# Sample attention inside the prompt heads, head sums in high and low parts, engines one head apart

### Which function is being tuned?

```python
def sb_attend(q, k, v, q_pos, k_pos, bias):
    z = einsum('bqhd,bkhd->bhqk', q, k) * SB_DH ** -0.5 + bias[None, :, None, None]
    valid = (k_pos[None, :] < q_pos[:, None])[None, None]
    log_stay = where(valid, log_sigmoid(-z), 0.0)
    after = cumsum(log_stay, axis=3, reverse=True) - log_stay
    w = where(valid, exp(log_sigmoid(z) + after), 0.0)
    return einsum('bhqk,bkhd->bqhd', w, v)
```

### What was edited?

The head sums take a high and a low fp32r copy of the softplus in place of the float32 tile, so each sum has two matmuls where it had one; VectorE makes the two copies. The diagonal mask is added by a matmul with the identity that opens the bank. The magnitude moves from VectorE to ScalarE. Three softplus tiles stand where two stood. Engines run a head at a time: while a head's sums are made, ScalarE and VectorE work on the softplus two heads on. Page logits are spread, one batch at a time, over the head loop; the sample's logits and softplus come in heads 5 and 6, its sums behind those of head 7, ahead of the last pair's output. The sample's value products use banks 2 and 7, and cached value pages land in other tiles.

```diff
+        Z_UNITS = [(0, 0, None), (0, 1, None), (0, 2, None), (1, 0, None), (1, 1, 0), (1, 2, 1), (2, 0, None),
+                   (None, None, 2), (2, 1, None), (2, 2, 3), (3, 0, None), (3, 1, None), (3, 2, 4),
+                   (None, None, 5), (None, None, 6), (None, None, 7)]
+        Z_STEP = [(6, 8), (8, 10), (10, 11), (11, 13), (13, 14), (14, 16), (16, 16), (16, 16)]
+        BATCH_UNIT = {b: n for n, (p, u, b) in enumerate(Z_UNITS) if b is not None}
+        PAIR_READY = {p: n + 1 for n, (p, u, b) in enumerate(Z_UNITS) if u == 2}
...
-            def prompt_z(p, u):
-
-                n = 3 * p + u
-                banks_ = ((0, 1), (2, 7))[n % 2]
-                k_, q_ = flat(proj[:, SK + p]), flat(proj[:, SQ + p])
+            def z_unit(n):
+
+                p, u, b = Z_UNITS[n]
+                banks_ = unit_banks(n)
                 if n >= 2:
                     pe.wait_ge(sig["z_out"], n - 1)
+                if p is not None:
+                    last = prompt_z(p, u, banks_)
+                if b is not None:
+                    if b == 0:
+                        pe.wait_ge(sig["setup_new"], 1)
+                    last = page_z(b, PS[:, banks_[0], 384:448])
+                last.then_inc(sig["z_full"], 1)
                 if u == 0:
                     blocks = [(j * P, j, j * P, (j + 1) * P) for j in range(4)]
+                    pe.wait_ge(sig["sum_r_made"], 1)
                 elif u == 1:
                     blocks = [(0, 0, P, SEQ)]
                 else:
                     blocks = [(0, 1, 2 * P, SEQ), (256, 2, 3 * P, SEQ)]
+                if u == 0:
+                    for hh in range(2):
+                        mm(PS[:, banks_[hh], :].rearrange("p (j q) -> p j q", j=4), ident_r,
+                           neg_r.unsqueeze(1).broadcast_to([P, 4, P]), start=True, stop=False)
                 for col, j, q0, q1 in blocks:
                     for hh in range(2):
                         r = slice(64 * hh, 64 * hh + 64)
                         last = mm(PS[:, banks_[hh], col:col + q1 - q0], k_[r, j * P:(j + 1) * P], q_[r, q0:q1],
-                                  start=True, stop=True)
-                for at_, b in unit_pages(p, u):
-                    last = page_z(b, PS[:, banks_[at_], 384:448])
-                last.then_inc(sig["z_full"], 1)
+                                  start=u > 0, stop=u > 0 or j == 3)
+                return last
...
 
             def prompt_sums(h):
 
-                s_ = sb_s[h % 2]
-                pe.wait_ge(sig["sp_ready"], h + 1)
+                parts = [sp_low[h % 3][:, a_:b_] for a_, b_ in ((0, 512), (512, 1280))]
+                pe.wait_ge(sig["sp_low_ready"], h + 1)
                 pe.wait_ge(sig["d_ready"], h)
-                mm(PS[:, 4, :], tri[:], s_[:, 0:512], start=True, stop=True)
-                mm(PS[:, 5, 0:384], tri[:], s_[:, 512:896], start=True, stop=False)
-                mm(PS[:, 5, 0:384], ones[:], s_[:, 128:512], start=False, stop=False)
-                mm(PS[:, 5, 128:384], ones[:], s_[:, 896:1152], start=False, stop=False)
-                mm(PS[:, 5, 256:384], ones[:], s_[:, 1152:1280], start=False, stop=True)
-                mm(PS[:, 6, 0:384], tri[:], s_[:, 896:1280], start=True, stop=False)
-                mm(PS[:, 6, 0:256], ones[:], s_[:, 256:512], start=False, stop=False)
-                mm(PS[:, 6, 128:256], ones[:], s_[:, 1152:1280], start=False, stop=False)
-                mm(PS[:, 6, 256:384], ones[:], s_[:, 384:512], start=False, stop=True).then_inc(sig["c_full"], 1)
+
+                def both(out, mask, at_, n, start=False, stop=False):
+                    for i, (diag, rest) in enumerate((sp_high[h % 2], parts)):
+                        src = diag[:, at_:at_ + n] if at_ < 512 else rest[:, at_ - 512:at_ - 512 + n]
+                        last = mm(out, mask, src, start=start and i == 0, stop=stop and i == 1)
+                    return last
+
+                both(PS[:, 4, :], tri_r, 0, 512, start=True, stop=True)
+                both(PS[:, 5, 0:384], tri_r, 512, 384, start=True)
+                both(PS[:, 5, 0:384], ones_r, 128, 384)
+                both(PS[:, 5, 128:384], ones_r, 896, 256)
+                both(PS[:, 5, 256:384], ones_r, 1152, 128, stop=True)
+                both(PS[:, 6, 0:384], tri_r, 896, 384, start=True)
+                both(PS[:, 6, 0:256], ones_r, 256, 256)
+                both(PS[:, 6, 128:256], ones_r, 1152, 128)
+                both(PS[:, 6, 256:384], ones_r, 384, 128, stop=True).then_inc(sig["c_full"], 1)
...
-            pairs = SB_HEADS // 2
-            for p, u in ((0, 0), (0, 1), (0, 2), (1, 0)):
-                prompt_z(p, u)
-            pe.wait_ge(sig["setup_new"], 1)
-            prompt_z(1, 1)
-            for p in range(pairs):
-                prompt_sums(2 * p)
-                if p + 1 < pairs:
-                    prompt_z(p + 1, 2)
-                if p:
-                    prompt_out(p - 1)
-                prompt_sums(2 * p + 1)
-                if p + 2 < pairs:
-                    prompt_z(p + 2, 0)
-                    prompt_z(p + 2, 1)
-            prompt_out(pairs - 1)
-
+            def sample_z():
+
+                for p in range(4):
+                    last = mm(PS[0:N_SAMPLE, 7, 0:256].rearrange("p (b k n) -> p k b n", b=DEC_BATCH, k=4)[:, p],
+                              flat(proj[:, SK + p])[:, SEQ:T], q_block[:, p], start=True, stop=True)
+                last.then_inc(sig["zs_full"], 1)
+
+            def sample_sums():
+
+                pe.wait_ge(sig["z_out"], len(Z_UNITS))
+                pe.wait_ge(sig["sp_ready"], SB_HEADS + 2)
+                new = slice(0, N_SAMPLE)
+                mm(PS[:, 0, :], tri[:], s_past, start=True, stop=False)
+                mm(PS[:, 0, 0:256], ones[:], s_past[:, 256:512], start=False, stop=False)
+                mm(PS[:, 0, 0:256], ones[new, :], s_new, start=False, stop=False)
+                mm(PS[:, 0, 256:512], ones[new, :], s_new, start=False, stop=True)
+                mm(PS[new, 1, 0:256], tri[new, new], s_new, start=True, stop=True).then_inc(sig["c_full"], 1)
+
+            for n in range(Z_STEP[0][0]):
+                z_unit(n)
+            for h in range(SB_HEADS):
+                prompt_sums(h)
+                if h == 7:
+                    sample_sums()
+                    prompt_out(3)
+                elif h % 2 == 0 and h:
+                    prompt_out(h // 2 - 1)
+                for n in range(*Z_STEP[h]):
+                    z_unit(n)
+                if h == 5:
+                    sample_z()
 
...
+            def soft_part(h):
+
+                act.wait_ge(sig["z_out"], PAIR_READY[h // 2])
+                if h >= 3:
+                    act.wait_ge(sig["c_full"], h - 2)
+                fn(sb_s[h % 3], sb_z[h % 6], ACT.Abs).then_inc(sig["abs_ready"], 1)
+                log_part(h, sb_s[h % 3])
+
             def weight(n, w_):
                 act.wait_ge(sig["d_ready"], n + 1)
                 fn(w_, w_, ACT.Exp).then_inc(sig["w_ready"], 1)
 
             pairs = SB_HEADS // 2
-            for u in range(3):
-                logits(0, u)
-            log_part(0, sb_s[0])
-            log_part(1, sb_s[1])
-            logits(1, 0)
-            logits(1, 1)
-            for p in range(pairs):
-                if p + 1 < pairs:
-                    logits(p + 1, 2)
-                weight(2 * p, sb_z[2 * p % 6])
-                if p == 1:
+            for n in range(3):
+                logits(n)
+            soft_part(0)
+            logits(3)
+            logits(4)
+            soft_part(1)
+            logits(5)
+            for h in range(SB_HEADS):
+                if h + 2 < SB_HEADS:
+                    soft_part(h + 2)
+                elif h == 6:
+                    log_part(SB_HEADS, s_past)
+                    log_part(SB_HEADS + 1, s_new)
+                weight(h, sb_z[h % 6])
+                if h == 2:
                     split(Step(-1), "out", None)
-                if p + 1 < pairs:
-                    log_part(2 * p + 2, sb_s[0])
-                weight(2 * p + 1, sb_z[(2 * p + 1) % 6])
-                if p + 2 < pairs:
-                    logits(p + 2, 0)
-                if p + 1 < pairs:
-                    log_part(2 * p + 3, sb_s[1])
-                if p + 2 < pairs:
-                    logits(p + 2, 1)
-
-
-            log_part(SB_HEADS, s_past)
-            log_part(SB_HEADS + 1, s_new)
+                for n in range(*Z_STEP[h]):
+                    logits(n)
             weight(SB_HEADS, w_past)
             weight(SB_HEADS + 1, w_new)
-
...
+            dve.wait_ge(sig["masks_made"], 2)
+            for dst, mask in ((ones_r, ones), (tri_r, tri), (ident_r, ident), (neg_r, neg_diag)):
+                ins = v.tensor_copy(dst, mask[:])
+            ins.then_inc(sig["sum_r_made"], 1)
...
-            def masked(p):
-
-                dve.wait_ge(sig["z_out"], 3 * p + 1)
-                for hh in range(2):
```

(170 more changed lines are left out.)

13 lines of the change are left out of this document (removed).

### What does the profiler show before the change?

One profiled execution on the slowest core, in us unless ns is written; L12 is line 12 of the kernel. 1 busy time (PEld: TensorE's weight loads), 2 busy tenths in 40 slices (PEclk: granted clock), 3 DMA queues, 4 the chain that ended last, 5 costly groups with the idle time before them and its releaser, 6 DMA issues.

```text
span 1321.3 us, 22578 instructions
## 1 busy us (share of the span) xinstructions
PE 1253.5 (95%) x9576; PEld 1191.6 (90%) x9576; DVE 599.3 (45%) x785; ACT 430.7 (33%) x555; POOL 94.9 (7%) x127
## 2 busy tenths in 40 slices
PE   6999999999999999999798789999999999999895
PEld 6999999999998999998566379999999999999794
DVE  5443422344436585553454262754341233433647
ACT  4322122222234333111563182432222222233534
POOL 7100000000010011120100001000000000001001
PEclk9999999999999999999889689899999999999898
DMA  5222222222132122130422132022222322124201
GB/s 197 91 69 95 71 96 88 96 95 83 41 122 92 49 78 67 51 116 17 156 87 79 63 113 96 1 80 80 87 72 96 103 89 95 59 74 151 69 1 68
DMA packets 40803, 110.16 MB, mean 83 GB/s; under 512 B 4962, under 2 KB 7026, under 8 KB 40610
## 3 DMA queue, kind: packets, MB, share of 16 engines
q1 hardware_dynamic: 38930, 103.13, 23.8%
q0 software_dynamic: 1232, 5.01, 1.1%
q10 hardware_dynamic: 576, 1.08, 0.2%
HBM read 103.57 MB, written 5.64 MB: 83 GB/s over the span
## 4 chain that ended last, share of the span: by engine, by line
PE 88%; ACT 5%; DVE 4%; issue 2%; DMA 1%; SPq 0%; ACTq 0%; DVEq 0%
PE PS L502 67%; PE PS L513 9%; PE PS L758 1%; PE PS L534 1%; ACT w_hi L1030 1%; DVE w_lo L1439 1%; PE PS L904 1%; PE PS L785 1%; PE PS L895 1%; DMA raw<-in_w_in 1%; PE PS L984 1%; PE PS L665 0%; PE PS L927 0%; PE PS L815 0%; PE PS L906 0%
## 5 line engine op out<-in xcount | busy, mean ns | idle before, releaser
L502 PE MATMUL PS<-a_hi,w_hi 128*128 128x272 f32 x1680 | 353.2, 292 | 12.4 <-DVE w_lo L1612 7.7
L502 PE MATMUL PS<-a_lo,w_hi 128*128 128x272 f32 x1680 | 349.9, 290 | 0.0
L502 PE MATMUL PS<-a_hi,w_lo 128*128 128x272 f32 x1680 | 348.0, 288 | 0.0
L502 PEld LDWEIGHTS PS<-a_hi,w_hi 128*128 128x128 f32 x1680 | 265.4, 190 | 17.2 <-issue 11.7
L1439 DVE TENSOR_TENSOR w_lo<-raw,w_hi 128x2048 fp32r<-128x2048 f32 (+3 forms) x95 | 182.9, 1925 | 202.8 <-ACT w_hi L1030 202.8
L502 PEld LDWEIGHTS PS<-a_lo,w_hi 128*128 128x128 f32 x1680 | 266.2, 190 | 0.0
L502 PEld LDWEIGHTS PS<-a_hi,w_lo 128*128 128x128 f32 x1680 | 265.9, 190 | 0.0
L1030 ACT ACTIVATE w_hi<-raw 128x2048 fp32r<-128x2048 f32 (+3 forms) x95 | 151.6, 1596 | 73.7 <-PE PS L502 63.6
L1133 ACT ACTIVATE work<-work 128x544 f32<-128x544 f32 x44 | 29.1, 661 | 326.6 <-DVE work L1537 326.6
L1537 DVE TENSOR_TENSOR work<-PS,rstd 128x544 f32<-128x544 f32 x43 | 31.2, 726 | 211.6 <-PE PS L502 202.7
L502 PE MATMUL PS<-h_hi,w_hi 128*128 128x272 f32 x584 | 121.0, 289 | 0.0
(11 more groups left out here) (388 smaller groups left out, 1577.2 us busy)
## 6 DMA issues: line engine op xcount, KB each, us to landing
raw<-in_f_in SPq DMA_DIRECT2D x86, 512.0 KB, 4.4
raw<-in_f_out SPq DMA_DIRECT2D x32, 384.0 KB, 3.4
raw<-in_f_out SPq DMA_DIRECT2D x32, 320.0 KB, 3.1
raw<-in_w_rest SPq DMA_DIRECT2D x40, 256.0 KB, 2.8
k_pages<-in_cache_sb_k SPq DMA_DIRECT2D x16, 256.0 KB, 2.8
raw<-in_w_out SPq DMA_DIRECT2D x8, 512.0 KB, 4.8
raw<-in_ple_w_gate SPq DMA_DIRECT2D x8, 512.0 KB, 4.3
x<-in_x SPq DMA_DIRECT2D x8, 272.0 KB, 7.1
```

Source lines behind the costliest of these rows:

```text
L502: last = mm(PS[0:width, 4 * quad + 2 * c + half, 0:HALF], wt[:, cols], act[:, k, half * HALF:(half + 1) * HALF], start=(k == 0 and n == 0) ...
```

### What were the times without the change?

| what | us |
|---|---|
| median of 3 runs (1320.59 to 1323.2) | 1321.71 |
| the profiled execution's own time | 1323.19 |
| its span in the profile | 1321.3 |
| TensorE busy in the span | 1253.5 |
| VectorE busy | 599.3 |
| ScalarE busy | 430.7 |
| GpSimd busy | 94.9 |

### What was expected?

The prediction took TensorE to pace the head loop and the lone sample chain to bound the tail, with the merge waiting for the sample outputs. 12 + 12 - 2 = 22 us saved gave 1300 us, range 1290 to 1311.

### What happened to the run time?

Run time went down by 2.4%.

The changed kernel takes 1291.86 us (median of 4 runs, 1287.5 to 1294.44) where the kernel before takes 1322.08 (4 runs, 1320.59 to 1323.2): a ratio of 0.9764, 95% interval 0.9744 to 0.9785, so 30.2 us less. The profiled execution took 1294.44 us; its span is 1292.5. In what follows a clock is the granted clock of TensorE in a stretch, as a share of full speed (1.00). One execution of the kernel before, taken beside the first three experiments, needed 1426.31 us at a mean clock of 0.81; it is left out of the medians and ratios.

A forecast was written before the change was run, and what follows sets the result against it.

The forecast's parts named there:

- 12 us of cheaper head sums: Head loop: sums in high and low parts replace float32 sums, 1.5 us net saved per head, 12 for eight.
- 12 us of a shorter tail: After the last head's sums: of the lone sample chain's 19.9 us before the value products about 8 remain, 12 saved.
- 2 us lost at the start: Ahead of the first sums: two more steps before they can begin cost about 2 us.
- the side: Whole kernel: faster, same or slower than before; faster was given 0.93, same 0.03, slower 0.04.
- TensorE sets the pace of the head loop: Head loop: in 22 us, two heads, TensorE is busy 21.57 us, VectorE needs 12.36 and ScalarE 12.58.
- The other side: Head loop: ScalarE and VectorE set 10.5 us a head, not 9.4; TensorE's clock drops; about 1325 us; slower 0.04.
- about even: VectorE in the head loop: loses mask and magnitude, gains high copy and low subtraction, with about no net change.

The follow-up runs named there:

- the first three experiments: The changed kernel with float32 head sums (1293.33 us), with the sample's logits, softplus and sums behind the last pair's output (1310.36 us), and with both (1314.12 us).

### Why was the prediction right in its sum and wrong in its terms?

The prediction gave 1300 us, 22 less than before, from 12 us of cheaper head sums, 12 us of a shorter tail and 2 us lost at the start, in a range of 1290 to 1311. Measured were 1291.86, 30.2 less: the side was right, the time lies near the lower end of the range, and two terms were mis-sized while one was left out. By putting parts back one after the other, the three are 18.5 us for the sample attention, 3.8 for the cheaper sums and 8.0 for the order of the engines. That the sum came out is in part luck: too much for one term was made up by too little for the others.

**Main cause: the sample attention no longer runs alone behind the heads.** With its logits, softplus and sums put back behind the last pair's output the kernel took 1310.36 us, 18.5 more. The prediction had the mechanism and gave it 12 us. The stretch from the last head's sums to the sample outputs went from 32.65 to 13.25 us, so 19.4 were won. Of the chain ahead of the value products the prediction left 8 us; 5.34 remain, a gain of 14.5. The other 4.9 it did not count at all: the value products, the same 64 matmuls with their gathering, went from 12.80 us at a granted clock of 0.61 to 7.91 at 1.00. TensorE now comes to them from 5.34 us in which it was busy throughout; before, it came from a chain in which it was busy 10.36 of 19.85 us. With the sample put back they took 12.84 us at 0.60, in the new banks and tiles: it is the clock.

**The step that failed: that TensorE sets the pace of the head loop, so that 12 us of cheaper sums become time.** The size of the saving in work was about right: at the full clock a head's sums take 2.71 us in two parts, and the kernel with float32 sums ran the second head's from 661.87 to 666.29, 4.42 us; 1.7 us a head against the 1.5 forecast, 13.7 for eight heads. But with float32 sums the changed kernel took 1293.33 us, only 1.5 more, and with the sample behind the loop the same step was worth 3.8. The loop, from first to last sums, was 64.31 us with TensorE busy throughout at a clock of 0.94; with the cheap sums it was 58.46, with 4.5 us idle and a clock of 0.85. So 5.9 us of the 13.7 were left in the loop.

The main wait has a name: the split of the output projection's first weights, 1.9 us of ScalarE and 2.3 of VectorE, stands inside the loop and holds back the low part of the fifth head, with TensorE idle 3.67 us. With that split ahead of the loop, where both engines wait anyway, the kernel took 1285.18 us and the loop 51.14 at a clock of 0.93. That loop is 13.2 us shorter than the one with float32 sums: with the wait gone, nearly the whole saving in work shows in the loop. The prediction leaned on a stretch of the kernel before in which TensorE was busy 21.57 of 22 us. That was true of float32 sums; it was read as if it would stay true once the busiest engine had less to do.

Not all that the loop won reached the time either. Of the two executions with a profile the one with cheap sums is 1.0 us longer: it lost 2.2 us ahead of the first sums and 4.6 behind the sample outputs (566.65 us against 562.03), in code that both kernels share. From 60 to 100 us behind the outputs its clock was 0.91, in the other 1.00. Whether the change brings that about or only these executions is not shown. The one execution of the changed kernel at a mean clock of 0.979 took 1287.5 us, 5.8 less than the median of 1293.33 with float32 sums, whose executions had 0.979 to 0.981.

On the price itself the Trainium skill, "FP8 and Floating Point Precision", section "TensorE Precision Notes", says that true float32 takes four passes through the array. The traces agree in direction: 4.42 us for 2560 columns is 1.73 ns a column, 2.71 for 5120 is 0.53, a factor of 3.3 with the many short products in it.

**The term left out: the order of the engines.** The prediction counted only a cost of 2 us at the start. With float32 sums and the sample behind the loop, so that the order, three softplus tiles, the mask on TensorE, the magnitude on ScalarE and the spread page logits are left, the kernel took 1314.12 us, 8.0 less than before, ratio 0.9947 (0.9929 to 0.9965). In that loop TensorE was busy 62.02 of 62.06 us at a clock of 0.97; in the kernel before 71.25 of 74.95 at 0.87. Moving the weight split ahead of the loop in the kernel before, and nothing else, won 4.7 us, ratio 0.9962 (0.9946 to 0.9979), and its loop took 69.72 us at 0.93. In the new order with float32 sums the same split, still inside the loop, does not stop TensorE; that this is much of the 8.0 us is an inference, as the two moves were not tried together. Whether the third softplus tile does this is open: with two tiles the kernel took 1318.26 us, but its ratio of 0.9953 (0.9932 to 0.9975) overlaps that with three. The mask and the magnitude moved off VectorE and the spread page logits were not tried by themselves.

**Head loop and start together** came out as forecast, by the wrong terms: from the first logits to the end of the last head's sums 85.3 us became 75.1, 10.2 less where 12 and 2 made 10. That is luck: the order of the engines alone, with float32 sums and the sample behind the loop, brings 85.3 to 77.6. The first sums do start 6.3 us later after the first logits. A logit unit and a second batch's pages, 24 of the 28 products more that stand ahead of them, are work moved and not added.

**The other side**, a loop paced at 10.5 us a head by ScalarE and VectorE with 1325 us in all, was not reached: a head takes 7.3 us (58.46 over eight), with VectorE busy 44.16 and ScalarE 43.17 us. Its mechanism was there all the same, at the fifth head, where TensorE waited 3.67 us and ran the sums behind it at a clock of 0.57. VectorE's round did grow: the high copy and the low subtraction take 2.62 us a head, the mask and the magnitude that they replace took 2.18, which the prediction had put as about even.

### What carries over to other kernels?

When the busiest engine gets cheaper work, ask at once what the next round trip is and what foreign work stands in it: here 4 us of weight preparation inside the loop hid more of the gain than the loop's own passes (3.67 us of TensorE's idle time against 0.8), and moving it to a place where its engines wait was worth 6.7 us. A chain that runs alone can cost more than its length: here the matmuls behind it took 12.8 us at a clock of 0.60 where they take 7.9 at 1.00, and that belongs in the sum. Where two cuts act on the same loop, price each with the other in and out; the cheaper sums were worth 1.5 us with the sample inside the loop and 3.8 with it behind.

### What was not expected of the hardware?

VectorE's copy into the high part, a cast to fp32r, took 0.55 us for 768 columns where the subtraction for the low part took 0.95, though both read float32 from SBUF. The Trainium skill, "VectorE: DVE Perf Modes", section "The perf-mode tier table (the rule you actually need)", gives a float32 copy in SBUF twice the rate of a two-tensor operation; the trace comes near it, at 1.7 times.

How far a stretch of idle time reaches was also more than expected: behind the 3.67 us gap in the changed kernel the next head's sums took 4.70 us at a clock of 0.57, where the head after it took 2.71 at 1.00. But the clock fell without a gap too. The seventh head's sums took 4.80 us at 0.55, and in the 5.19 us before them TensorE was busy throughout, with 32 page-logit products of 8 columns and 8 products of 64. With the weight split ahead of the loop these sums still took 4.37 us at 0.61. With float32 sums and the sample behind the loop, the seventh head's sums ran at 1.00 behind 32 such page-logit products, so what decides it is not shown.
